# Attention scores of two steps issued together, and the transposes of q and k two steps earlier

**Profiler page.** How to read it: one execution, slowest core, us unless ns; L and a number is a source line. 1 busy time by engine, 2 the same in 40 slices (tenths; PEclk the granted TensorE clock), 3 DMA queues, 4 the chain that set the end, 5 groups by cost and what they waited for, 6 DMA issues and landing times.

```text
span 2771.6 us, 51742 instructions; the slowest of 8 cores (2746.7 to 2771.6 us)
## 1 busy us (share of the span) xinstructions
PE 2347.9 (85%) x17507; PEld 1276.3 (46%) x17507; DVE 1499.2 (54%) x2870; ACT 1205.4 (43%) x1739; POOL 845.0 (30%) x1095
## 2 busy tenths in 40 slices
PE   3788888878999949996888888888699996799867
PEld 2455555544444424454445555455344443344623
DVE  4577665564454643333875677555644548333356
ACT  4466656655212432222766665666522125222233
POOL 4433344541000122223653344444300001322221
PEclk8799999989999969998999999999899998899989
DMA  5544443332522246686335434343144222668733
GB/s 150 71 65 59 58 59 58 51 50 61 140 39 36 61 126 234 205 256 216 124 96 74 58 59 66 51 69 70 18 104 101 39 35 70 233 199 231 261 129 129
DMA packets 67694, 291.69 MB, mean 105 GB/s; under 512 B 12256, under 2 KB 13552, under 8 KB 57456
## 3 DMA queue, kind: packets, MB, share of 16 engines
q0 software_dynamic: 39104, 211.81, 36.0%
q1 hardware_dynamic: 28336, 76.56, 7.7%
HBM read 336.86 MB, written 97.62 MB: 157 GB/s over the span
## 4 chain that ended last, share of the span: by engine, by line
PE 66%; DVE 15%; issue 9%; ACT 4%; POOL 2%; DMA 2%; another core or an unknown queue 1%; DVEq 1%; SPq 0%; ACTq 0%; POOLq 0%
PE PSa L1342 12%; PE PSa L791 11%; PE PSa L1347 6%; PE PSa L1731 5%; PE PSa L1700 5%; PE PSa L1710 5%; PE PSa L1018 3%; PE PSa L971 3%; PE PSa L960 2%; PE PSa L1025 2%; PE PSa L1358 2%; DVE PR L742 2%; PE PSa L697 1%; DVE TB L518 1%; PE PSa L1804 1%
## 5 line engine op out<-in xcount | busy, mean ns | idle before, releaser
L791 PE MATMUL PSa<-wsl,hT 128*128 128x384 bf16 x1792 | 382.0, 341 | 47.4 <-DVE x_sb L828 18.0
L1342 PE MATMUL PSa<-hT,wsl 128*128 128x512 bf16 x1536 | 365.8, 381 | 1.8 <-DVE yT L1115 1.8
L1374 ACT ACTIVATE TB<-PSa 128x512 bf16<-128x512 f32 x192 | 114.6, 597 | 431.8 <-PE PSa L1342 426.6
L994 ACT ACTIVATE x_sb<-PSa 128x1024 bf16<-128x1024 f32 x224 | 226.8, 1026 | 150.4 <-PE PSa L971 113.3
L987 ACT ACTIVATE x_sb<-PSa 128x1024 bf16<-128x1024 f32 x224 | 226.7, 1024 | 92.8 <-PE PSa L960 91.5
L791 PEld LDWEIGHTS PSa<-wsl,hT 128*128 128x128 bf16 x1792 | 152.7, 100 | 182.2 <-issue 123.3
L1342 PEld LDWEIGHTS PSa<-hT,wsl 128*128 128x128 bf16 x1536 | 150.8, 98 | 184.8 <-issue 5.4
L826 DVE COPY TFa<-PSa 128x256 f32<-128x256 f32 x224 | 94.4, 422 | 228.8 <-PE PSa L791 223.8
L1347 PE MATMUL PSa<-yT,wsl 128*128 128x512 bf16 x768 | 197.1, 379 | 0.0
L926 POOL TENSOR_TENSOR R<-x_sb 128x520 bf16<-128x520 f32 (+1 forms) x160 | 167.6, 1077 | 55.6 <-PE PSa L1025 55.6
L1758 DVE TENSOR_TENSOR TFa<-TFa,PSa 128x512 f32<-128x512 f32 (+2 forms) x112 | 62.1, 554 | 225.8 <-PE PSa L1710 140.1
(11 more groups left out here) (294 smaller groups left out, 4426.8 us busy)
## 6 DMA issues: line engine op xcount, KB each, us to landing
wgu_s<-moe_w_gu POOLq DMA_DIRECT2D x16, 2048.0 KB, 21.1
wsl<-w_mix POOLq DMA_DIRECT2D x48, 384.0 KB
wdn_s<-moe_w_dn POOLq DMA_DIRECT2D x16, 1024.0 KB, 26.6
y_s<-PR SPq DMA_DIRECT2D x28, 512.0 KB
wsl<-w_unit POOLq DMA_DIRECT2D x14, 768.0 KB
x_sb<-x SPq DMA_DIRECT2D x5, 2048.0 KB, 9.1
h_s<-yT SPq DMA_DIRECT2D x32, 256.0 KB, 2.5
x_sb<-x_s SPq DMA_DIRECT2D x4, 2048.0 KB, 10.5
```

Of the source, the lines that this page charges most:

```text
L791: ins = e.matmul(bk[:, 0:384], hT[:, k, tsl(t)], wv[:, k, 0:384], start=(k == 0), stop=(k == 7))
L994: e.activation(P, PSa[:, b0:b0 + 2, :].rearrange("p b c -> p (b c)"), AF.Exp, scale=0.125).then_inc(*e_act.up(li, u, i))
L1342: ins = e.matmul(pb[bg], wv[:, k, :], hT[:, k, qsl(q)], start=(k == 0), stop=(k == 7))
```

**Timings so far.**

- time, median of runs: 2773.52 us
- profiled execution, span of the slowest core: 2771.6 us (cores: 2746.7 to 2771.6)
- TensorE (PE) busy: 2347.9 us, 85%
- VectorE (DVE) busy: 1499.2 us, 54%
- ScalarE (ACT) busy: 1205.4 us, 43%
- GpSimd (POOL) busy: 845.0 us, 30%
- mean granted TensorE clock of that core: 0.927

**Computes.**

```python
dq = rms_norm(dq.reshape(B, S, DIFF_HEADS, 2, HEAD_DIM), diff_qn_g[l])   # HEAD_DIM = 64
dk = rms_norm(dk.reshape(B, S, DIFF_HEADS, 2, HEAD_DIM), diff_kn_g[l])
q1, q2 = partial_rotary(dq[:, :, 0]), partial_rotary(dq[:, :, 1])
k1, k2 = partial_rotary(dk[:, :, 0]), partial_rotary(dk[:, :, 1])
...
s1 = einsum('bhqd,bhkd->bhqk', q1, k1) * scale        # causal
s2 = einsum('bhqd,bhkd->bhqk', q2, k2) * scale
a = _masked_softmax(s1, mask) - lam * _masked_softmax(s2, mask)
outs.append(einsum('bhqk,bhkd->bhqd', a, v))
```

**Patch.** In steps of units 1 to 3 the score products of two steps are issued one after the other, into all four score banks, with the mask products of both behind them. The pair goes ahead of the jobs of each even step, two steps ahead of its own first step. The value products of step n are issued in step n instead of n+1. The transposes of q and k of units 1 to 3 are jobs 9 steps after the end of their group's projection, not 11. Before, `score_pe` was called for each step.

```diff
--- before.py
+++ after.py
@@ -369,7 +369,7 @@
         RAW_AT = [{n: [(k[1], k[2]) for k in v if k[0] == "P" and k[3]] for n, v in parts.items()} for parts in PARTS]
         GROUPS_AT = [{n: [(u, t // 4) for u, t in v if t % 4 == 3] for n, v in raw.items()} for raw in RAW_AT]
         U_AT = {n: [(k[1], k[2]) for k in v if k[0] == "U" and k[3]] for n, v in PARTS[0].items()}
-        K_AT = [{n + 11: v for n, v in groups.items() if v} for groups in GROUPS_AT]
+        K_AT = [{n + (9 if v[0][0] < 4 else 11): v for n, v in groups.items() if v} for groups in GROUPS_AT]
         W_AT = {n + 6: v for n, v in U_AT.items() if v}
         Y_AT = {START[u] + i: (u, g) for u in UNITS for i, g in (((10, 0), (17, 1), (28, 2)) if u < 4 else ((8, 0), (17, 1), (29, 2)))}
         Y_AT.update({START[u] + 7: (u - 1, 3) for u in UNITS if u})
@@ -941,6 +941,31 @@
             e.wait_ge(*k_tp.at(li, u, g))
             e.tensor_copy(QK[u % 2][:, :, g * 512:(g + 1) * 512], pbb(job_bank(li, "K", u, g)).rearrange("p (a c) -> p a c", a=2)).then_inc(*k_copy.up(li, u, g))
 
+
+        def score_pair_pe(e, li, n):
+            for g in (n, n + 1):
+                u, i = FLAT[g]
+                T, m = DSTEPS[i]
+                if m == 0 and T % 2 == 0:
+                    e.wait_ge(*k_copy.at(li, u, T // 2))
+                if g >= 2:
+                    e.wait_ge(*e_act.at(li, *FLAT[g - 2]))
+                b0 = 2 * (g % 2)
+                for b in range(2):
+                    c0 = 128 if m == T and b else 0
+                    for a in range(2):
+                        pa = slice(a * 64, (a + 1) * 64)
+                        ins = e.matmul(pb[b0 + a][:, b * 256:b * 256 + 256 - c0], QK[u % 2][pa, 1, tsl(2 * m + b)], QK[u % 2][pa, 0, T * 256 + c0:(T + 1) * 256], start=(m < T or b == 0), stop=(m < T))
+                if m < T:
+                    ins.then_inc(*s_mm.up(li, u, i))
+            for g in (n, n + 1):
+                u, i = FLAT[g]
+                T, m = DSTEPS[i]
+                if m == T:
+                    for b in range(2):
+                        for a in range(2):
+                            ins = e.matmul(pb[2 * (g % 2) + a][:, b * 256:b * 256 + 128], ident_b[:], negm[:], start=False, stop=(b == 1))
+                    ins.then_inc(*s_mm.up(li, u, i))
 
         def score_pe(e, li, u, i):
             g = flat_no[(u, i)]
@@ -1139,14 +1164,19 @@
                 e.wait_ge(*lp_dve.at(li - 1, NT - 1))
             score_pe(e, li, 0, 0)
             for n in range(STEPS):
-                if n + 1 < STEPS:
-                    score_pe(e, li, *FLAT[n + 1])
+                if START[1] - 1 <= n < START[4] - 2:
+                    if n == START[1] - 1 or n % 2 == 0:
+                        score_pair_pe(e, li, n + (1 if n % 2 else 2))
+                elif n != START[4] - 1 and n + 1 < STEPS:
+                    score_pe(e, li, *FLAT[n + (2 if n == START[4] - 2 else 1)])
                 for job in step_jobs(kind_of(li), n):
                     job_pe(e, li, job)
-                if n == START[1] + 1:
+                if n == START[1]:
                     e.wait_ge(*ones_pool.at(li))
-                if n >= 1:
+                if 1 <= n < START[1] or n > START[4]:
                     value_pe(e, li, *FLAT[n - 1])
+                if START[1] - 1 <= n < START[4]:
+                    value_pe(e, li, *FLAT[n])
             value_pe(e, li, *FLAT[STEPS - 1])
             y_pe(e, li, 7, 3)
```

**Estimate beforehand.** TensorE's own order of work was taken to bound the attention of units 1 to 3. From 2773.5 us, -12 (pairing) +25 (transposes) +7 (values) gave 2793 us, within 2%, range 2763 to 2826 us.

**After the run.** New time over old: 1.0268, so slower.

The changed kernel takes 2.68% more time than the one before (ratio 1.0268, 95% interval 1.0233 to 1.0303), or some 74 us. The forecast was 2793 us, +20 us, within 2%. The profiled execution of the changed kernel took 2845.82 us, with a span of 2844.2 us on its slowest core; by core the spans are 2820.5 to 2844.2 us.

The account below looks back on a forecast made before the run.

Parts of the forecast that it names:

- TensorE's own order of work sets the end: Attention of units 1 to 3: TensorE busy 178.8 of 209.3 us, some 15% idle, mostly waiting for VectorE to empty projection banks.
- Pairing saves 0.11 us a pair, 12 us: Score products, units 1 to 3: entering and leaving half-height form is saved once in two steps, 54 pairs, two layers, 12 us.
- ScalarE fits in: it has 2.5 us of work in the 3.9 us of a pair: Units 1 to 3: ScalarE's 1.23 us of work a step fits within a pair's time; no cost was charged.
- The transposes wait 48 us gross, 25 us net: TensorE stands 1 to 3 us at most of 24 groups for q and k operands; VectorE catching up offsets perhaps half.
- The value of a new tile comes nearer to the output copy: 7 us: Value products one step nearer the 0.58 us copy freeing their banks: 48 tiles at 0.1 to 0.2 us, 7 us.
- The strongest way to the other side: VectorE's delays behind each early transpose add to stalls: 60 us and more, 2835 us; slower by over 2% had chance 0.11.

**Why the prediction was wrong.**

The forecast was 2793 us, in a range of 2763 to 2826 us; the kernel came out 2.68% slower, some 2848 us.

**The main cause: jobs and lists that keep their places while transposes, scores and values run ahead of them.** Nothing is lost in the pairing or in the amount of work: TensorE is busy for 179.1 us in units 1 to 3 of the first layer, against 181.4 us before, and the stretch is 30 us longer. The lead does it, in two halves of like size that add up.

- *Transposes two steps earlier: 39 to 40 us.* Alone in the kernel before they cost 1.45%; put back in the changed kernel they returned 1.42%. GpSimd hands over their operand 5.6 us after VectorE begins to scale it (5.8 us before), and VectorE's scaling has its fixed place among copies that wait for TensorE. TensorE stood 40.7 us for GpSimd in the changed kernel, against 2.5 us.
- *Scores and values one step ahead of the jobs: 35 us.* With the transposes back in their place the kernel was still 1.26% slower, while pairs issued one step nearer, in the same order of scores and values, were 0.33% faster than before; so the lead itself cost some 44 us, and the pairing gave 9 us of it back. What differs is the place of everything else beside them. ScalarE reached the root of a group's sum before VectorE had summed, and stood for it 40.2 us in two layers, against 15.6 us before; the exponentials behind it in the list were late, and scores waited for their banks. Moving only ScalarE's squares and roots one step later cut those waits to 12.9 us and the loss to 0.56%. Moving the work on the output tiles one step earlier as well left 0.13%, with an interval that holds zero.

As a sum, where the forecast had -12 for the pairing, +25 for the transposes, +7 for the values and nothing for ScalarE, +20 us in all, the runs give -9 for the pairing, +39 for the transposes and +44 for the lead of scores and values, +74 us.

Step by step:

**"TensorE's own order of work sets the end."** Right for the kernel before, but read as more than it says. A share of 85% was had with each engine's fixed list at one certain distance from the others. The busy time of ScalarE (133 of 209 us) told nothing of how far ahead of VectorE its list could run.

**"Pairing saves 0.11 us a pair, 12 us."** Right: pairs alone saved 0.33%, some 9 us. Four score products (L960) take 0.32 us from their start to the start of the next work, in the kernel before; the projection half (L791) behind them takes 0.66 us, and 0.65 us behind full-height mask products (L964); L1018 are value products:

```profile
232.93 0.39 PE L960 MATMUL PSa<-x_sb 64*128 64x256 bf16 x4
233.25 0.82 PE L791 MATMUL PSa<-wsl,hT 128*128 128x384 bf16 x4
233.91 0.62 PE L1018 MATMUL PSa<-x_sb 128*128 128x129 bf16 x8
...
236.07 0.40 PE L964 MATMUL PSa<-negm,ident_b 128*128 128x128 bf16 x4
236.31 0.81 PE L791 MATMUL PSa<-wsl,hT 128*128 128x384 bf16 x4
236.96 0.62 PE L1018 MATMUL PSa<-x_sb 128*128 128x129 bf16 x8
```

From the kernel with pairs alone (score products are L958 there):

```profile
230.44 0.61 PE L958 MATMUL PSa<-x_sb 64*128 64x256 bf16 x8
230.98 0.82 PE L791 MATMUL PSa<-wsl,hT 128*128 128x384 bf16 x4
```

Eight products take 0.54 us, 0.10 to 0.11 us less than twice four, and the work behind them is slowed by about 0.01 us: some 12 us for 108 pairs, as forecast, of which 9 us were seen. (TensorE's waits between 160 and 420 and between 1440 and 1720 us were 88 us with pairs alone, against 80 before; that may be the rest.) The critical chain cuts its pieces at other points and shows 0.76 and 0.65 us for the same two projection halves; whoever goes by it charges 0.1 us that the starts don't show. That two products of half height run together at all agrees with the Trainium skill, "TensorE: Matmul & The Clock Gate", Part 3: Packing small matmuls — row/col tiling, by which several small matmuls can run concurrently in different tiles of the array: four times 256 columns would be 0.43 us one after another at 2.4 GHz (an estimate), and the trace has 0.32 us with the change of form in it. The Trainium skill's "TensorEngine Tiling (Array Packing)", Key Properties, says that changing the tiling mode drains TensorE; the 0.11 us that each visit to the half-height form takes beyond its columns agrees.

**"ScalarE fits in: it has 2.5 us of work in the 3.9 us of a pair."** This is the step that failed. The sum of work did fit (131 us of 239.7). But ScalarE works in order, and its exponentials stand behind roots and output copies that wait for VectorE. Before, such a delay of ScalarE was hidden by one more step of jobs; the lead took that step away. In the changed kernel the scores waited 37 us for exponentials, against 6.5 us before; the forecast had this cost at zero.

**"The transposes wait 48 us gross, 25 us net."** The mechanism was right, and 40.7 us of waits are near the gross figure. The net was mis-sized: it was forecast at 25 us and measured 39 to 40. Alone, 62 us of waits cost 40 us, and within the full change 39 us came back when the transposes were put in place again. Waits for VectorE's copies did shrink by about half of the new waits (by some 31 us with early transposes alone), but a lower granted clock (0.90 against 0.94 in units 1 to 3 of the second layer) went with them. And VectorE itself now stands longer: its waits for projection products grew from 223.8 us over the span to 250.0 with early transposes alone and to 277.0 us in the changed kernel.

**"The value of a new tile comes nearer to the output copy: 7 us."** Those waits were 22 us against 3 us. Whether they are a cost by themselves was not isolated: they stayed at 23 us while 19 us were won back by moving ScalarE's squares and roots. Values one step later made the kernel 33 us slower than the changed one (3.86% over the kernel before): with scores two steps ahead, ScalarE then waits for values, both ahead of exponentials, whose buffers they free, and ahead of the output copy.

**The strongest way to the other side** named delays of VectorE behind the early transposes, 60 us and more, at 2835 us and with 11%. That its number is close to the 2848 us that came is luck: the transposes cost 39 to 40 us, and the other half ran through ScalarE's list, which it didn't name. The fixed list of each engine should have been asked what stands ahead of the work that was to be ready sooner.

What stays open: the kernel with ScalarE's and the outputs' entries moved (ratio 1.0013, 0.9978 to 1.0047) is some 13 us slower than pairs alone (0.9967, 0.9952 to 0.9981), with intervals that just touch. One candidate shows in its trace: the transposes wait 14.1 us for GpSimd, against 5.3 us before the outputs' entries were moved and 2.3 us with pairs alone. The place of the jobs beside the tiles' ends is another. Neither was tried. The gain of the last move, 12 us, is itself not clear of the two intervals.

**What to carry to other kernels.**

When engines walk a common list of steps, issuing one engine's work a step earlier takes a step of slack from every entry that stands ahead of its inputs on the other engines. Go through each of those in-order lists and look for entries that wait on a third engine, rather than adding up busy time. A gain from regrouping (here pairs, 0.33% faster alone) should first be had at the lead there is: the same order of scores and values, with the jobs one step later beside it, took 1.26% more time than the kernel before.

**What the runs showed of the hardware that was not expected.**

Going over to products of half height and back costs TensorE some 0.11 us a visit, however many products the visit holds: four score products of 256 columns take 0.32 us and eight take 0.54 us, where their columns alone, two products side by side at 2.4 GHz, would be 0.21 and 0.43 us (an estimate). What comes behind is hardly slower: 0.66 against 0.65 us for four projection products of 384 columns. The forecast had this cost from the four products alone; that it doesn't grow with the length of the visit was an assumption there, and is measured here.
